# Sample attention rows copied straight to the merge's buffer, with four merge weights asked for earlier

**Profile.** One profiled execution on the slowest core, in us unless ns is written; L12 is line 12 of the kernel. 1 busy time (PEld: TensorE's weight loads), 2 busy tenths in 40 slices (PEclk: granted clock), 3 DMA queues, 4 the chain that ended last, 5 costly groups with the idle time before them and its releaser, 6 DMA issues.

```text
span 3628.9 us, 28653 instructions
## 1 busy us (share of the span) xinstructions
PE 2823.6 (78%) x7810; PEld 1282.4 (35%) x7810; DVE 2666.6 (73%) x5556; ACT 930.2 (26%) x1844; POOL 2318.5 (64%) x2214
## 2 busy tenths in 40 slices
PE   7999978868797767777777777887787777877655
PEld 5644433333342333333334333432243323322211
DVE  4214887889787868786879678967897777667675
ACT  5322311122122312232224222422242214312110
POOL 0100565667567766776777677766777677666776
PEclk9999999989999799988998999899989999989978
DMA  7543999999999999999999999999999999999998
GB/s 238 201 144 134 342 418 418 412 409 409 419 411 396 386 411 419 411 374 407 407 407 377 393 417 410 377 413 419 405 361 399 408 408 393 359 374 389 389 401 322
DMA packets 404600, 1359.62 MB, mean 375 GB/s; under 512 B 47540, under 2 KB 51764, under 8 KB 403291
## 3 DMA queue, kind: packets, MB, share of 16 engines
q0 software_dynamic: 315616, 1148.34, 80.0%
q1 hardware_dynamic: 62162, 163.81, 12.1%
q10 hardware_dynamic: 26664, 45.64, 3.4%
HBM read 1329.82 MB, written 27.80 MB: 374 GB/s over the span
## 4 chain that ended last, share of the span: by engine, by line
POOL 24%; DMA 23%; PE 13%; issue 10%; DVE 8%; ACT 1%; SPq 0%; DVEq 0%; ACTq 0%; POOLq 0%
POOL t_ring L1255 24%; DMA t_ring<-in_peer_v,t_idx 15%; PE ps L1508 5%; DMA t_ring<-in_peer_u,t_idx 4%; PE ps L1344 4%; DVE t_ring L2060 3%; DVE t_acc L2081 2%; DMA t_big<-in_peer_w_query 1%; PE ps L1492 1%; DMA t_big<-in_w_out 1%; DMA keyT<-in_cache_k_sb 1%; PE ps L1283 1%; ACT t_pTr L1535 0%; PE ps L1460 0%; DVE t_big L1771 0%
## 5 line engine op out<-in xcount | busy, mean ns | idle before, releaser
L1508 PE MATMUL ps<-t_ring,t_diag 128*128 128x512 f32 (+1 forms) x2472 | 1295.9, 652 | 458.1 <-DMA t_ring<-in_peer_v,t_idx 430.7
L1255 POOL DMA_INDIRECT t_ring<-in_peer_u,t_idx x1088 | 1132.4, 1041 | 750.6 <-issue 264.1
L1255 POOL DMA_INDIRECT t_ring<-in_peer_v,t_idx x1088 | 1169.1, 1075 | 401.6 <-issue 273.7
L2060 DVE CUSTOM_DVE_ANT_0 t_ring<-t_ring,ps 128x1024 f32<-128x1024 f32 x960 | 1163.3, 1215 | 353.1 <-DMA t_ring<-in_peer_u,t_idx 348.1
L1508 PEld LDWEIGHTS ps<-t_ring,t_diag 128*128 128x128 f32 (+1 forms) x2472 | 449.3, 199 | 1185.1 <-DMA t_ring<-in_peer_v,t_idx 766.9
L2081 DVE SCALAR_TENSOR_TENSOR t_acc<-t_ring,t_wgt,t_acc 128x1024 f32<-128x1024 f32 x469 | 603.2, 1286 | 139.0 <-DMA t_ring<-in_peer_v,t_idx 129.6
L1492 PE MATMUL ps<-val,keyT 128*128 128x512 f32 x800 | 382.6, 614 | 54.3 <-DMA val<-in_w_in 39.8
L1344 PE MATMUL ps<-t_big,t_pTr 128*128 128x512 f32 x696 | 338.8, 631 | 61.9 <-DMA t_big<-in_w_out 20.1
L1700 ACT ACTIVATE t_diag<-ident,t_wgt 128x128 f32<-128x128 f32 x583 | 223.0, 398 | 523.8 <-PE ps L1508 497.7
L1535 ACT COPY t_pTr<-ps 128x512 f32<-128x512 f32 (+3 forms) x216 | 110.5, 512 | 571.6 <-PE ps L1283 570.6
L1492 PEld LDWEIGHTS ps<-val,keyT 128*128 128x128 f32 x800 | 150.1, 196 | 228.9 <-issue 177.7
(11 more groups left out here) (229 smaller groups left out, 2240.2 us busy)
## 6 DMA issues: line engine op xcount, KB each, us to landing
t_big<-in_peer_w_query SPq DMA_DIRECT2D x72, 512.0 KB, 7.9
t_big<-in_w_out SPq DMA_DIRECT2D x65, 512.0 KB, 8.0
val<-in_w_in ACTq DMA_DIRECT2D x52, 512.0 KB, 10.1
wraw<-in_w_in SPq DMA_DIRECT2D x40, 512.0 KB, 5.6
t_ring<-in_peer_u,t_idx POOLq DMA_INDIRECT x1088, 7.5
t_ring<-in_peer_v,t_idx POOLq DMA_INDIRECT x1088, 7.5
t_big<-in_w_proj_sb SPq DMA_DIRECT2D x19, 512.0 KB, 10.9
proj_d<-val ACTq DMA_DIRECT2D x36, 256.0 KB, 5.9
```

Source lines behind the costliest of these rows:

```text
L1255: pool.indirect_dma_start(row(kind, e, s), None, table, bass.IndirectOffsetOnAxis(ap=idx[:, e % 2, s:s + 1], axis=0)).then_inc(s_ring[g % ...
L1508: m = nc.tensor.matmul(ps[0:n, c, :], diag[:, v_place[e, s] % NDG, 0:n], row("v", e, s)[:, c * CH:(c + 1) * CH], start=v_first(e, s), stop ...
L2060: nc.vector.tensor_tensor_reduce(out=row("u", e, s), in0=row("u", e, s), in1=x_row, scale=1.0, scalar=0.0, op0=ALU.mult, op1=ALU.add, accu ...
```

**Old kernel.**

- time, median of 3 runs (lowest to highest): 3629.79 us (3624.76 to 3631.36)
- profiled execution, its own time: 3630.8 us
- span of that execution, mean granted clock: 3628.9 us, 0.931
- busy, PE / DVE / ACT / POOL: 78% / 73% / 26% / 64%
- memory traffic over the span: 1359.62 MB, 374 GB/s
- chain that ended last, by engine: POOL 24%, DMA 23%, PE 13%, issue 10%, DVE 8%

**Task.**

```python
def layer(h, attend):
    xn = rms_norm(h, norm_mix[l])
    qa, ka, va, qb, kb, vb, ga, gb = project_mixer_inputs(xn, w_in[l])
    o_a, o_b = attend(qa, ka, va, qb, kb, vb)     # differential (4 heads of 128), stick-breaking (8 of 64)
    h = h + merge_branches(o_a, o_b, ga, gb, subln_g, lam_init, w_proj_diff[l], w_proj_sb[l], w_out[l])
    h = h + peer_ffn(rms_norm(h, norm_ffn[l]), w_query, sub_keys, peer_u[l], peer_v[l])
    return h, ka, va, kb, vb

def merge_branches(o_a, o_b, ga, gb, subln_g, lam_init, w_pa, w_pb, w_o):
    o_a = rms_norm(o_a, subln_g) * (1.0 - lam_init)
    y_a = o_a.reshape(b, t, W_DIFF) @ w_pa
    y_b = o_b.reshape(b, t, W_SB) @ w_pb
    return (jax.nn.sigmoid(ga) * y_a + jax.nn.sigmoid(gb) * y_b) @ w_o

def peer_ffn(xn, w_q, sub_keys, u_tab, v_tab):     # 8 heads x 16 experts for each token
    ...                                            # top-k of product keys -> idx, g
    act = gelu(einsum('td,thkd->thk', xb, u_tab[idx]))
    return einsum('thk,thkd->td', g * act, v_tab[idx])
```

**Change tried.** The sample's rows no longer go through the buffer `attn_d` in memory: each block is copied on chip from `oa` or `ob` to `o_sb`, once for each of its two halves, so 24 copies for a batch in place of 12 stores, and the reload of all rows is gone. ScalarE's norm waits for all of the copies. The first four weight blocks that the sample's merge takes through the ring (weights 5 to 8) are asked for behind the sixth batch's copies and value pages instead of behind the reload.

```diff
--- before.py
+++ after.py
@@ -110,7 +110,6 @@
         return ctx.enter_context(nc.semaphore(name))
 
     proj_d = dram("proj_d", (T, W_IN))
-    attn_d = dram("attn_d", (NS, D))
     dist_d = dram("dist_d", (HA + 1, LINE))
     slab_d = dram("slab_d", (HA + 1, P, SLAB))
 
@@ -693,7 +692,6 @@
             s_Tc = semaphore("t_taken")
             s_PV = semaphore("a_PV")
             s_Oc = semaphore("a_Oc")
-            s_oin = semaphore("m_oin")
             s_gin = semaphore("m_gin")
             s_xin = semaphore("m_xin")
             s_wr = [semaphore(f"m_wr{n}") for n in range(4)]
@@ -1148,13 +1146,15 @@
                             src = src.rearrange("p (u r) -> p u r", r=P)
                         sp.dma_start(home, src).then_inc(s_wkept, 16)
 
-            def sync_weights(sp, t):
+            SAMPLE_EARLY = [w for t, w in through_ring if t == NPT]
+
+            def sync_weights(sp, t, blocks=range(NW)):
                 if not is_sample(t):
                     sp.wait_ge(s_w, t * 8 + 8)
 
                     sp.wait_ge(s_T, turned(t, 12))
                     sp.dma_start(x_sb, x_all[0][tile(t), :]).then_inc(s_xin, 16)
-                for n in range(NW):
+                for n in blocks:
                     if is_kept(t, n):
                         continue
                     load = through_ring.index((t, n))
@@ -1213,13 +1213,15 @@
                         load_keys(b + 2)
 
                     sp.wait_ge(d_Oc, 2 * b + 2)
-                    rows = slice(b * TD, (b + 1) * TD)
-                    for h in range(HA):
-                        sp.dma_start(attn_d[rows, h * P:(h + 1) * P],
-                                     oa[h * TD:(h + 1) * TD, h * P:(h + 1) * P]).then_inc(d_store, 16)
-                    for h in range(HB):
-                        sp.dma_start(attn_d[rows, CH + h * 64:CH + (h + 1) * 64],
-                                     ob[h * TD:(h + 1) * TD, h * 64:(h + 1) * 64]).then_inc(d_store, 16)
+
+                    for half in range(2):
+                        rows = slice(half * NS + b * TD, half * NS + (b + 1) * TD)
+                        for h in range(HA):
+                            sp.dma_start(o_sb[rows, h * P:(h + 1) * P],
+                                         oa[h * TD:(h + 1) * TD, h * P:(h + 1) * P]).then_inc(d_store, 16)
+                        for h in range(HB):
+                            sp.dma_start(o_sb[rows, CH + h * 64:CH + (h + 1) * 64],
+                                         ob[h * TD:(h + 1) * TD, h * 64:(h + 1) * 64]).then_inc(d_store, 16)
                     if b + 2 < NB_DEC:
                         load_values(b + 2)
                     if b == 3:
@@ -1227,9 +1229,9 @@
                         for _half, to in HALVES:
                             sp.dma_start(x_sb[to, :], x_all[1]).then_inc(s_xin, 16)
                             sp.dma_start(gates[to, :], proj_d[SEQ:T, GA:W_IN]).then_inc(s_gin, 16)
-                sp.wait_ge(d_store, 16 * NB_DEC * (HA + HB))
-                for _half, to in HALVES:
-                    sp.dma_start(o_sb[to, :], attn_d[:, :]).then_inc(s_oin, 16)
+                    if b == 5:
+
+                        sync_weights(sp, NPT, SAMPLE_EARLY[:4])
 
             def sync_program(sp):
                 for t in range(NPT):
@@ -1238,7 +1240,7 @@
 
                 sp.wait_ge(s_route, NPT)
                 sync_sample(sp)
-                sync_weights(sp, NPT)
+                sync_weights(sp, NPT, SAMPLE_EARLY[4:])
                 for e in range(NPT - 1, NPT + 1):
                     sync_finish(sp, e)
                 sp.wait_ge(s_yst, 16 * (NPT + 1))
@@ -1594,7 +1596,8 @@
                     act.wait_ge(s_PV, t * 12 + 12)
                     nc.scalar.copy(o_sb[:, CH:D], ps[:, 7, :]).then_inc(s_Oc, 1)
                 elif kind == "norm_o":
-                    act.wait_ge(s_oin, 32)
+
+                    act.wait_ge(d_store, 16 * NB_DEC * 2 * (HA + HB))
                     act_norm_o(act, t)
                 elif kind == "gates":
                     act.wait_ge(s_gin, t * 16 + (32 if is_sample(t) else 16))
@@ -2040,7 +2043,7 @@
                     dve.wait_ge(d_O, b + 1)
                     if b:
 
-                        dve.wait_ge(d_store, 16 * b * (HA + HB))
+                        dve.wait_ge(d_store, 16 * b * 2 * (HA + HB))
                     nc.vector.tensor_copy(oa, ps[0:HA * TD, 6, :]).then_inc(d_Oc, 1)
                     nc.vector.tensor_copy(ob, ps[0:HB * TD, 7, :]).then_inc(d_Oc, 1)
 
```

**After the run.** Run time went up by 1.0%.

| | before | after |
|---|---|---|
| time, median of 10 runs each (lowest to highest) | 3626.98 us (3613.78 to 3631.36) | 3663.95 us (3653.25 to 3672.95) |
| ratio after / before, 95% interval | | 1.0104 (1.0089 to 1.012) |
| profiled execution, its own time | 3630.8 us | 3662.3 us |
| its span, granted clock | 3628.9 us, 0.931 | 3660.4 us, 0.927 |

The change makes the kernel 1.04% slower, about 37 us. The time is added while the sample's batches run.

A forecast was written before the change was run, and what follows sets the result against it. It took the sample's turn to be bound by engines waiting for one another in program order, with a serial last link before the merge. Norm -5, keys +4 and early weights +1 summed to 0: 3630 us, range 3620 to 3639.

The forecast's parts named there:

- the keys asked for behind them: At the fourth batch, keys asked for about 4 us later than 3108.32 hold TensorE: a loss of up to 4 us.
- by the same issue rate the 24 stores end about 4.0 us later: Last batch: doubled stores at the old issue rate end about 4.0 us later and land at about 3192.0.
- in most of them the sync queue waits afterwards and absorbs it: In the other seven batches, the sync queue's waiting absorbs the doubled stores in most, but not at the fourth: up to 4 us.
- The gain: Last link before the merge: without the reload the norm starts 5.0 us earlier than 3197.0, nearly all reaching the merge.
- The early weights: Four weights, 2.1 MB or 5.6 us of traffic, compete with gathers on the chain; most comes back at the merge, 1 us charged.
- The strongest way to slower: Keys' delay kept whole, early weights push gathers 5.6 us, shortened merge meets later weights' transfers: about 3638 us; slower's chance 0.21.

**Why the prediction was wrong.**

**What bounds the kernel there.** I said that a batch's stores hold up what stands behind them on the sync queue, and that the keys asked for behind them are on the chain of waits at the fourth batch. That mechanism was right, and its size was not. The kernel went from 3626.98 to 3663.95 us (ratio 1.0104, 1.0089 to 1.012), mainly because the one queue that fetches the key and value pages is held 16 us a batch by 24 copies in place of 4 us by 12 stores. Its round of work in a batch grew from 13.2 to 25.7 us, longer than five of the seven intervals between batches had been. From the first batch's result to the last one's the batches took 192.7 us in place of 157.5, and TensorE waited 38.7 us for keys in place of 13.9. Holding the old kernel's queue with 22 unused register loads a batch, and no copy added, gave a ratio of 1.0073 (1.0048 to 1.0098), 183.9 us for the batches and 45.4 us of waits for keys. So the held queue by itself makes 26 of the 35 us.

**The step that failed: "by the same issue rate the 24 stores end about 4.0 us later".** I took the 0.34 us that an issue to memory holds the queue and used it for a copy from SBUF to SBUF. Such a copy holds it 0.66 us, twice as long. So doubled issues at doubled length are four times the time, +12 us a batch and not +4. With the count doubled alone (24 stores to memory) the ratio was 1.005, with the length doubled alone (12 copies on chip) 1.0034, with both 1.0092 (early weights left out).

**The second step: "in most of them the sync queue waits afterwards and absorbs it".** I charged one batch of eight, 4 us. For an added 4 us this nearly holds. With 24 stores to memory the batches took 9.9 us longer, of which 8.2 us lie in the one interval that waits for the keys asked for behind the fourth batch's stores; the other six, some longer and some shorter, add up to 1.7. Even there the charge was half of what came: the keys were asked for 3.9 us later, as I had it, but then also took 4.2 us longer to land (22.92 in place of 18.70 us), which I had put at nothing. For the real +12 us it fails: the queue had some 7 us to spare in an ordinary batch (20 to 21 us less a round of 13.2), and all seven intervals grew, by 0.9 to 8.4 us, in sum 35 us.

**The gain: the norm was to start 5.0 us earlier.** It came out the other way. The link from the last batch's result to the norm went from 16.0 to 20.5 us. The reload that is saved took 9.0 us, from its issue at 3187.95 to the norm at 3197.0, but the 24 copies take 16.0 us to issue and the norm starts another 4.5 us later. At 0.34 us each they would have taken 8.2 us, and with the same 4.5 us the link would be 12.7 us, a gain of some 3 us; this is an estimate from these rows, and no run shows it. So the term that I put at -5 was +4.5.

**The early weights: 1 us.** With the first four weight blocks asked for at their old place the kernel took 3656.6 us, ratio 1.0092 (1.0069 to 1.0115) against 1.0104 (1.0089 to 1.012) with them. The 1 us that I charged can't be told from nothing, nor from a few microseconds: the last two intervals between batches, in the first of which they are asked for, took 48.4 us with them and 43.2 without, in one trace each.

**The strongest way to slower** that I gave, 3638 us, had the right route (late keys) and again the size of one batch, so that it too stayed below every run after the change (3653.25 us the fastest). Its own terms, 4 us for the keys and 5.6 for the weights on 3629.8, make 3639 us. Gain and loss of the sum were both worked out from too short an issue time, and both came out slower.

**What fell on the way.** VectorE's wait for the copies to land, 17.0 us in the trace, looked like a cause; with two result buffers the wait went and the time did not (ratio 1.0096). Late keys alone were my first theory; asked for by ScalarE they held TensorE only 5.7 us, and the time stayed (1.0089). Waits for the gates (28.0 us) and for the copies' landing (23.4 us), both behind the same full queue, stood in their place; the load on ScalarE that this adds may have its part. With half of the copies issued by ScalarE (1.011) the sync queue was relieved and the time didn't come back, because the copies then held ScalarE; so the case that would close the argument, the 24 copies kept and no engine on the path held by them, wasn't run.

**What stays open.** The register loads account for 26 us of the 30 to 35 us that the batches take longer with 24 copies, and their last link, from the last batch's result to the norm, is 13.6 us and has none of the 4 us that the copies add there. Whether what is left is all from that link and the slightly longer round, or partly from the copies' transfers, the intervals are too wide to say. TensorE's granted clock over the batches fell from 0.92 to 0.84, and to 0.85 with the register loads, so it comes with the held queue; how much of the time it makes isn't shown. Why an issue that ends on chip takes twice as long isn't shown by any run here.

**What to carry to other kernels.**

Count each in-order queue as an engine: add up its issue times for one round of the loop and compare that with the round's period, interval by interval and not only with a usual one. Here 4 to 8 us more a batch, with a round still within the usual 20 to 21 us, cost the batches 10 to 14 us, in the case of 24 stores nearly all of it in the one interval whose keys were already late; 12 us more, past that period, cost 26 to 35 us, spread over all seven. Take the issue time from a transfer of the same kind, source and destination both. And where many small copies take the place of one large reload, weigh their issues on one queue against the reload: here 12 us more of issue in each of eight batches took the place of a reload of 9 us, once.

**What the runs showed of the hardware.**

- A direct copy of a block of 8 rows (2 or 4 KB) holds the sync queue 0.62 us by its record (624/624/625 ns) when it ends in SBUF and 0.30 us when it ends in memory (263/295/548 ns), and in steady issue 0.66 and 0.34 us. The medians are the same with 12 and with 24 of them a batch and for either size (295 ns to memory; 624 and 625 ns on chip); single issues took longer, up to 1.54 us to memory and 1.47 us on chip.
- With copies on the sync queue and on ScalarE's at the same time, each is slower than alone: medians of 704 and 718 ns for the copies of branch B's rows, against 624.
- A register load from SBUF on the sync queue, one after another, holds it 0.56 to 0.58 us (14 loads in 8.1 us, 22 in 12.4). The same load between page transfers left gaps of 0.75 to 1.0 us, which is why 14 of them held the queue for less than I had worked out.
- Key pages of 256 KB asked for at the same place of the program, behind x and the gates, landed 18.70 us after their issue before, 18.33 after the change and 22.92 with 24 stores to memory; in that last run the 24 stores issued right behind them took 15.3 us of the queue in place of some 8.
